# Asking for the next stage's first weights without waiting for the gathered expert rows

## The diff under test

Both places lose the wait for the two halves of the gathered rows. The waits for the last use of each slot (`gu21` for slots 0 and 1, `d21` for slot 2, `gu22` for slots 3 and 4, `d22` for slot 5) stay. No transfer and no instruction of an engine is added or taken away. Slots 0 to 4 are filled in the first place, slots 0 to 5 in the second.

```diff
@@ -841,9 +841,6 @@
                     if u < MIX_SLOTS:
                         if u < EARLY:
                             sp.wait_ge(P0.sem, P0.at(f"row{u}"))
-                        if l and u == 0:
-                            for t in range(TT):
-                                sp.wait_ge(ys_full[t], l * 32)
                         nb = LAST_BLOCK[u // 3]
                         if l:
                             sp.wait_ge(MP.sem, MP.at(f"gu{nb}" if u % 3 < 2 else f"d{nb}", l - 1))
@@ -903,9 +900,6 @@
                 s = u % SLOTS
                 if u < SLOTS:
 
-                    if u == 0:
-                        for t in range(TT):
-                            sp.wait_ge(ys_full[t], 64)
                     nb = LAST_BLOCK[s // 3]
                     sp.wait_ge(MP.sem, MP.at(f"gu{nb}" if s % 3 < 2 else f"d{nb}", 1))
                 else:
```

## What the kernel has to compute

```python
for l in range(DEPTH):                       # DEPTH = 2
    h = rmsnorm(x, norm1_g[l]) * (1.0 + sc1) + sh1
    x = x + g1 * token_mix(h, positions, w_in[l], ...)
    h = rmsnorm(x, norm2_g[l]) * (1.0 + sc2) + sh2
    x = x + g2 * grouped_moe(h, w_router, router_bias, w_gate[l], w_up[l], w_down[l])
return rmsnorm(x, final_g)                   # then second_block(x, ...)

def grouped_moe(...):                        # 16 experts, 2 chosen for each token
    ...
    for e in range(N_EXPERTS):
        he = jax.nn.silu(t @ w_gate[e]) * (t @ w_up[e])
        y = y + combine[:, e:e + 1] * (he @ w_down[e]).astype(jnp.float32)
```

## Where the time went without the edit

| what | value |
|---|---|
| median of 3 runs | 1940.61 us |
| the profiled execution's own time | 1940.7 us |
| its span in the profile | 1939.1 us |
| TensorE matmul busy | 1859.4 us, 96% |
| VectorE, ScalarE, GpSimd busy | 761.4, 670.3, 65.3 us |
| mean DMA rate over the span | 279 GB/s |
| queue wait L846 (layer 0 to 1) for the gathered rows | 24.2 us |
| queue wait L910 (layer 1 to the second block) for the gathered rows | 24.3 us |

### Its profile

How to read it: one execution, slowest core, us unless ns; L and a number is a source line. 1 busy time by engine, 2 the same in 40 slices (tenths; PEclk the granted TensorE clock), 3 DMA queues, 4 the chain that set the end, 5 groups by cost and what they waited for, 6 DMA issues and landing times.

```text
span 1939.1 us, 28462 instructions
## 1 busy us (share of the span) xinstructions
PE 1859.4 (96%) x11852; PEld 1322.2 (68%) x11852; DVE 761.4 (39%) x1285; ACT 670.3 (35%) x1088; POOL 65.3 (3%) x128
## 2 busy tenths in 40 slices
PE   5999999989998999999999999999999999899998
PEld 3889785333335888785333336766799989689998
DVE  4683653000004683652000004213355566746554
ACT  3335531111114325531111112141244446645443
POOL 0000001000000000001100010000000000000000
PEclk8999998999999999999999999999999999999999
DMA  9779855999966675855999956879954434434440
GB/s 381 290 274 392 335 221 209 427 429 427 428 288 265 238 285 222 314 241 215 427 428 427 417 203 259 355 313 422 391 202 173 173 130 134 149 131 174 173 173 22
DMA packets 52755, 540.89 MB, mean 279 GB/s; under 512 B 6768, under 2 KB 11248, under 8 KB 21680
## 3 DMA queue, kind: packets, MB, share of 16 engines
q1 hardware_dynamic: 42800, 505.66, 64.6%
q0 software_dynamic: 9856, 33.82, 4.6%
HBM read 589.53 MB, written 28.84 MB: 319 GB/s over the span
## 4 chain that ended last, share of the span: by engine, by line
PE 82%; DVE 7%; DMA 4%; ACT 3%; DVEq 2%; SPq 1%; issue 1%; ACTq 0%
PE bank L1356 15%; PE bank L990 11%; PE bank L991 10%; PE bank L992 10%; PE bank L1381 7%; PE bank L1027 6%; PE bank L1036 4%; PE bank L1559 3%; PE bank L1507 2%; DMA mix<-in_w_up 2%; PE bank L1160 2%; DMA ring<-in_w_up 1%; PE bank L1486 1%; SPq L837 1%; PE bank L1334 1%
## 5 line engine op out<-in xcount | busy, mean ns | idle before, releaser
L990 PE MATMUL bank<-split_x,split_w 128*128 128x256 f32 x1024 | 290.0, 283 | 2.3 <-DVE split_w L2786 2.3
L991 PE MATMUL bank<-split_x,split_w 128*128 128x256 f32 x1024 | 289.8, 283 | 0.0
L992 PE MATMUL bank<-split_x,split_w 128*128 128x256 f32 x1024 | 289.8, 283 | 0.0
L2668 DVE TENSOR_TENSOR hidden<-cqkv,bank 128x256 f32<-128x256 f32 x46 | 19.4, 421 | 514.8 <-ACT cqkv L1911 514.8
L990 PEld LDWEIGHTS bank<-split_x,split_w 128*128 128x128 f32 x1024 | 196.6, 192 | 3.3 <-DVE split_w L2786 3.3
L992 PEld LDWEIGHTS bank<-split_x,split_w 128*128 128x128 f32 x1024 | 196.6, 192 | 0.0
L991 PEld LDWEIGHTS bank<-split_x,split_w 128*128 128x128 f32 x1024 | 196.6, 192 | 0.0
L2786 DVE TENSOR_TENSOR split_w<-ring,split_w 128x1024 fp32r<-128x1024 f32 x128 | 156.3, 1225 | 92.6 <-ACT split_w L2042 92.6
L991 PE MATMUL bank<-hx_lo,ring_lo 128*128 128x256 f32 (+1 forms) x656 | 185.4, 283 | 0.0
L2042 ACT ACTIVATE split_w<-ring 128x1024 fp32r<-128x1024 f32 x128 | 133.8, 1050 | 92.1 <-PE bank L992 91.4
L990 PE MATMUL bank<-hx_hi,ring_lo 128*128 128x256 f32 (+1 forms) x528 | 151.7, 287 | 0.0
(11 more groups left out here) (407 smaller groups left out, 2887.8 us busy)
## 6 DMA issues: line engine op xcount, KB each, us to landing
ring<-in_ada SPq DMA_DIRECT2D x48, 2048.0 KB, 11.6
ring<-in_w_gate SPq DMA_DIRECT2D x32, 2048.0 KB, 13.3
ring<-in_w_up SPq DMA_DIRECT2D x32, 2048.0 KB, 18.4
ring<-in_w_down SPq DMA_DIRECT2D x32, 2048.0 KB, 16.7
ring<-in_mlp_w SPq DMA_DIRECT2D x32, 2048.0 KB, 7.6
ring<-in_w_in SPq DMA_DIRECT2D x16, 2048.0 KB, 11.6
mix<-in_w_gate SPq DMA_DIRECT2D x14, 2048.0 KB, 15.6
mix<-in_w_up SPq DMA_DIRECT2D x14, 2048.0 KB, 20.2
```

The source lines that it names most:

```text
L990: pe.matmul(out, hi, x_hi, start=start, stop=False, **kw)
L991: pe.matmul(out, hi, x_lo, start=False, stop=False, **kw)
L992: return pe.matmul(out, lo, x_hi, start=False, stop=stop, **kw)
```

## Forecast, written ahead of the run

The prediction took the gathered rows, then the sum, residual and norms, to bound both transitions, not weight transfers. Late rows cost 6.5 us per transition, 13 for both; 1940.6 + 13 gave 1954 us, range 1943 to 1966.

## On the chip

Slower: a run takes 1.6% more time than it did.

The changed kernel takes 1971.4 us (median of 4 runs, 1969.04 to 1973.17), the kernel before 1940.8 us beside it (1939.84 to 1943.06). The ratio is 1.0155, with a 95% interval of 1.0138 to 1.0173: slower by 30.6 us. The profiled execution took 1972.62 us, its span is 1971.0 us.

A forecast was written before the change was run, and what follows sets the result against it.

The forecast's parts named there:

- nothing is gained: At both transitions VectorE's norm releases the next stage's first product, so queue waits of 24.2 and 24.3 us lie off the path.
- the early 4 MB (slots 0 and 1) delay the stores and with them the gather by some 4 us: Behind gate and up of block 21, 4 MB hold the engines about 10 us; gathers start near 1154.6.
- the first half to have no slack: First half of the gathered rows, weighted by ScalarE from 1158.85 us: no slack worth counting before the change.
- behind the down product of block 21, the last but one of the expert stage, come 2 to 4 MB more: Besides slots 0 and 1, 2 to 4 MB more move behind the down product of block 21, at 1157.25.
- lands 4 to 5 us late: First half of the gathered rows at each transition: lands 4 to 5 us late, after stores some 4 us later.
- 15.9 us for 512 KB beside streaming weights: Profile row cited in the prediction: 512 KB reads beside streaming weights took 15.9 us; a 512 KB gather lands after 5.2.
- the second half has 7 us of slack and adds about 2 us: Second half of the gathered rows meets the transfers of slots 2 to 5 and adds about 2 us; its slack is 7.
- The sum, 6.5 us for each transition: First half's 4 to 5 us late plus the second half's about 2 us: 6.5 us per transition, 13 for both.
- The way to the other side: Small transfers get turns between weights' packets, first half lands inside ScalarE's work; time stays 1940.5 us; within 0.2%: chance 0.15.

## Review

### Why the prediction was right in direction and half as large as it had to be

The main cause of the measured 30.6 us: the weights that are asked for early move ahead of, and between, the small transfers of expert rows that TensorE waits for at each of the two transitions. The last stores land 8.3 us after issue instead of 2.5, so the gather starts 5.8 us late; and the last transfer of the gather, beside 6 MB of weights, lands 19.5 us after issue instead of some 5.5. TensorE stands 15.8 us before the first gathered rows instead of 3.7. That makes 13.0 and 11.9 us by the trace of the changed kernel, and 14.6 and 11.6 by that of a repeat, in which they are all that the span grew. With the wait taken out of the first transition alone the kernel took 14.2 us more.

- That nothing is gained, since the next stage's first product is released by a norm and not by weights: right. The queue waits of 24.2 and 24.3 us vanished, the last of the weights landed some 6 us sooner in the span than before, and the DMA engines then stood idle.
- That the early 4 MB (slots 0 and 1) delay the stores and with them the gather by some 4 us: the mechanism was right; the delay measured 5.8 us. With only these two slots early, the two transitions lost 4.1 and 3.8 us, because about 1.6 us of it hid behind ScalarE's work; the prediction had taken the first half to have no slack.
- That behind the down product of block 21, the last but one of the expert stage, come 2 to 4 MB more: three requests came there at once, 6 MB (slots 2, 3 and 4), since gate and up of block 22 end ahead of that product.
- That the first half of the rows "lands 4 to 5 us late": this is the step that failed. It was weighted 11 to 12 us late: in the first transition 605.43 - 582.84 = 22.6 us behind the store's issue, against 592.65 - 581.22 = 11.4. The estimate let the first half's gather run free and had only the second half meet the 6 MB. But being late puts the whole gather beside them: it was issued at 592.0 us, the three requests from 592.8 to 593.7. The prediction had a row that spoke against it, 15.9 us for 512 KB beside streaming weights, and gave it no place in the sum. With one of the three (2 MB) left, the last gather landed 9.5 us after issue and the transitions lost 8.6 and 8.3 us; with none, 5.7 us, and 4.1 and 3.8. The two terms feed each other: the late stores alone cost about 4 us, the requests behind block 21 alone cost the gather nothing, both together 12 to 13.
- That the second half has 7 us of slack and adds about 2 us: the slack was right. A loss of 6.5 us behind 7 us of slack means last rows that are 13.5 us late, and they were later. In the first transition they landed 32.4 us behind the store's issue, against 12.6 before: 19.8 us late. Their slack was 6.8 us (TensorE took up the second half at 603.17 us, and needs 2.55 us from their landing, which was at 593.8). That leaves 13.0 us, all that this transition lost. In the second, 18.9 us late less 7.0 is 11.9, again the whole loss. So in the changed kernel the last gather sets the end, and the first half's 11 to 12 us come close to it; with 2 MB or none beside the gather it was the first half that set it.
- The sum, 6.5 us for each transition, was therefore half of the measured 12.5, and 1954 us fell short of 1971.4. Some 5 us of the first measurement weren't to be had from the traces of the transitions: the repeat gave 26.9 us, and the surplus outside the transitions was absent. What is left of it lies within the scatter of the runs; the kernel before itself ranged from 1938.3 to 1945.3 us over 19 runs in one series.
- The way to the other side, small transfers that get their turn between the weights' packets and so lose nothing: a turn is what they got, and it wasn't enough. In the stretch 578 to 616 us of the changed kernel the weights moved in 720 packets of 14.6 KB on average and the expert rows in 672 of 3.5 KB:

```profile
q1 hardware_dynamic: 720, 10.49, 66.5%
q0 software_dynamic: 672, 2.36, 17.7%
```

While both queues had work, they moved the same number of packets. These are the 4 us from 604 on of the kernel that asked for all weights behind the last store (packets, MB, share of the 16 engines):

```profile
q1 hardware_dynamic: 96, 1.31, 77.1%
q0 software_dynamic: 96, 0.39, 24.1%
```

In the 20 us from 592 on they were 466 and 468, in the changed kernel from 596 to 608 us 284 and 283. So they get equally many packets by turns, and the bytes go by the sizes of the packets; the sizes themselves were not varied. With turn for turn, 2.1 MB of rows go along with some 2.1 x 14.6 / 3.5 = 8.8 MB of weights, an estimate. It says that 2 and 6 MB beside the gather are through before the rows are, so each costs about its whole time, as measured (9.5 and 19.5 us). With 10 MB it takes one thing more: from 587 to 592 us 95 packets of weights (1.56 MB) moved to 14 of rows, and so the rows ended almost with the last weights, 26.0 us behind the last issue. Why the rows' packets began that late is open. The Trainium skill, page "DMA: Bandwidth & Descriptors", section "Queues, rings and completion order", states that each DMA engine goes round its queues packet by packet; the counts above agree with it, and they show that the share of bytes then goes to the queue with the large packets. The Trainium skill, same page, section "Rules for kernel authors", advises to issue a DMA early and wait for it late; here that costs 24.9 us, because a small transfer that is waited for sooner is in flight.

### What to carry to other kernels

A wait that keeps a bulk transfer back can be what gives a small, awaited transfer the DMA engines to itself: before taking it out, look for what is in flight between the old and the new time of the request, and whether the bulk bytes are needed any sooner. If not, there is nothing to win. In the runs here that kept the order of the slots, the loss of a transition stayed below the time of the bytes moved ahead at the full rate (2 MB, 4.9 us; all 10 MB, 24.5 us against 11.6 to 16.0 lost). Work the chain through in order: when the first small transfer is late, the next one starts later and may meet requests that it had escaped.

### What the runs showed that was not expected

- Starting the gather on time doesn't protect it. With all early requests held back until the last store had landed, the gather started as before and the kernel was the slowest of all, 1976.0 us, with 31.3 us lost in the two transitions against 24.9 and 26.2 in the changed kernel: the last of 2 MB of rows landed 26.0 us after issue, almost with the last of 10 MB of weights.
- Asking for the slots in another order has a price of its own: with slots 2 to 4 first, the slot that is read first came late, and ScalarE idled 6.22 us for it.
- TensorE's granted clock behind the same stop isn't the same from run to run. It had idled 3.69 us at the second transition of both these kernels, and then ran the same two products. In the kernel before, by the stretches:

```profile
1161.00:1165.00 4.00, 3.74 (x18) 3.51 (x18) 1.44 (x2) 0.13 (x1) 0.00 (x0) 0.50 1.00 344
1165.00:1169.00 4.00, 4.00 (x16) 1.31 (x16) 0.00 (x0) 0.00 (x0) 0.00 (x0) 0.76 1.00 430
```

In the kernel with slots 2 to 4 asked for first, 5.75 us later in its span:

```profile
1166.75:1170.75 4.00, 3.74 (x18) 3.41 (x20) 1.40 (x2) 0.04 (x1) 0.00 (x0) 0.61 0.99 410
1170.75:1174.75 4.00, 4.00 (x23) 1.69 (x20) 0.00 (x0) 0.69 (x2) 0.00 (x0) 1.00 1.00 426
```

The lower level, 1.2 GHz (0.50), lasted over 5 us in the one and was over in under 4 in the other: the down product took 4.62 us against 3.65, the product before it 3.79 against 3.40. That is the 1.4 us by which this transition was shorter than before. Nor does it take another kernel: in the two profiles of the changed kernel the same down product, at the first transition behind stops of 14.9 and 14.4 us, took 4.07 and 3.65 us. How much of the scatter between runs is made of such differences was not measured.
